# Expert weights of a two-layer MoE kernel: slots refilled in whole 2 MB transfers instead of half slots

**Profiler page.** One profiled execution on the slowest core, in us unless ns is written; L12 is line 12 of the kernel. 1 busy time (PEld: TensorE's weight loads), 2 busy tenths in 40 slices (PEclk: granted clock), 3 DMA queues, 4 the chain that ended last, 5 costly groups with the idle time before them and its releaser, 6 DMA issues.

```text
span 870.2 us, 9520 instructions
## 1 busy us (share of the span) xinstructions
PE 775.6 (89%) x3911; PEld 406.6 (47%) x3911; DVE 334.7 (38%) x608; ACT 195.6 (22%) x352; POOL 69.9 (8%) x101
## 2 busy tenths in 40 slices
PE   1699999999998899899999889876989999999982
PEld 0376676657656675424335342324542434334331
DVE  2252436658604756513223221224721323233213
ACT  3123224323203553202112011101410112111101
POOL 3100000000162541000000000001100000000000
PEclk9899999999998999999999999998999999999996
DMA  9967757707658857999999999999839999999991
GB/s 350 412 229 295 287 232 290 288 2 290 271 74 287 53 196 275 419 422 421 420 421 421 421 423 421 421 411 419 360 117 423 421 421 421 421 421 421 422 375 49
DMA packets 50046, 285.91 MB, mean 329 GB/s; under 512 B 5136, under 2 KB 6216, under 8 KB 19280
## 3 DMA queue, kind: packets, MB, share of 16 engines
q1 hardware_dynamic: 46720, 277.89, 78.5%
q0 software_dynamic: 3056, 6.81, 5.2%
q10 hardware_dynamic: 224, 0.57, 0.2%
HBM read 284.16 MB, written 1.07 MB: 328 GB/s over the span
## 4 chain that ended last, share of the span: by engine, by line
PE 62%; DMA 12%; SPq 10%; DVE 9%; issue 3%; ACT 2%; POOL 1%; ACTq 0%; POOLq 0%; DVEq 0%
PE bank L904 17%; PE bank L932 10%; SPq L518 10%; DMA sb_ring<-in_w_up 7%; PE bank L577 4%; PE bank L663 3%; PE bank L660 3%; PE bank L635 3%; PE bank L636 3%; PE bank L637 3%; DMA sb_mixer_arena<-in_rpb 3%; DMA sb_ring<-in_w_mod 2%; PE bank L885 2%; PE bank L886 2%; PE bank L946 2%
## 5 line engine op out<-in xcount | busy, mean ns | idle before, releaser
L904 PE MATMUL bank<-sb_ring,sb_gathered 128*64 128x512 f32 x512 | 142.3, 595 | 8.8 <-DMA sb_ring<-in_w_up 6.3
L904 PE MATMUL bank<-sb_ring_b,sb_gathered 128*64 128x512 f32 x512 | 142.2, 595 | 6.3 <-DMA sb_ring_b<-in_w_up 2.7
L904 PEld LDWEIGHTS bank<-sb_ring,sb_gathered 128*64 128x64 f32 x512 | 44.1, 137 | 80.0 <-issue 70.2
L904 PEld LDWEIGHTS bank<-sb_ring_b,sb_gathered 128*64 128x64 f32 x512 | 44.1, 137 | 76.2 <-issue 71.3
L932 PE MATMUL bank<-sb_ring,sb_moe_arena 128*64 128x512 f32 x256 | 74.2, 624 | 4.1 <-ACT sb_moe_arena L1267 4.1
L932 PE MATMUL bank<-sb_ring_b,sb_moe_arena 128*64 128x512 f32 x256 | 70.8, 595 | 2.8 <-ACT sb_moe_arena L1267 2.8
L1741 DVE TENSOR_TENSOR sb_moe_arena<-sb_moe_arena,bank 128x512 f32<-128x512 f32 x16 | 17.3, 1079 | 124.8 <-PE bank L904 124.8
L1755 DVE SCALAR_TENSOR_TENSOR sb_moe_arena<-bank,sb_moe_arena 128x512 f32<-128x512 f32 x32 | 22.6, 747 | 111.0 <-PE bank L932 111.0
L577 PE MATMUL bank<-sb_ring,sb_small 128*32 128x512 f32 x384 | 48.7, 633 | 15.1 <-DMA sb_ring<-in_w_mod 15.1
L663 PE MATMUL bank<-sb_mixer_arena,sb_ring 128*128 128x256 f32 (+1 forms) x192 | 57.1, 451 | 0.0
L1263 ACT ACTIVATE sb_moe_split<-sb_moe_arena 128x1024 fp32r<-128x1024 f32 x16 | 16.9, 1057 | 140.0 <-DVE sb_moe_arena L1755 140.0
(11 more groups left out here) (240 smaller groups left out, 1079.6 us busy)
## 6 DMA issues: line engine op xcount, KB each, us to landing
sb_ring<-in_w_mod SPq DMA_DIRECT2D x24, 2048.0 KB, 12.5
sb_ring_b<-in_w_gate SPq DMA_DIRECT2D x32, 1024.0 KB, 19.2
sb_ring_b<-in_w_up SPq DMA_DIRECT2D x32, 1024.0 KB, 20.3
sb_ring<-in_w_down SPq DMA_DIRECT2D x32, 1024.0 KB, 26.4
sb_ring<-in_w_gate SPq DMA_DIRECT2D x32, 1024.0 KB, 24.6
sb_ring_b<-in_w_down SPq DMA_DIRECT2D x32, 1024.0 KB, 24.8
sb_ring<-in_w_up SPq DMA_DIRECT2D x32, 1024.0 KB, 25.3
sb_ring<-in_w_in SPq DMA_DIRECT2D x8, 2048.0 KB, 17.6
```

Source lines behind the costliest of these rows:

```text
L904: last = mm(bank[64 * e:64 * e + 64, :], xT[:, k, at:at + 64], w[e][:, k * F:(k + 1) * F], start=k == 0, stop=k == KC - 1, tile_position=( ...
```

**Timings so far.**

| what | value |
|---|---|
| median of 3 runs | 873.37 us (871.11 to 876.05) |
| profiled execution, its own time | 872.05 us |
| profiled execution, span of the profile | 870.2 us |
| TensorE busy | 775.6 us, 89% |
| VectorE, ScalarE, GpSimd busy | 38%, 22%, 8% |
| bytes moved by DMA | 285.91 MB in 50,046 packets, 329 GB/s over the span |
| issues of expert weights | 32 each of six kinds, 1024 KB each, 19.2 to 26.4 us from issue to landing |
| first load of expert weights issued | 337.2 us |
| expert stages of layer 1 on TensorE | 365 to 585 us |
| expert stages of layer 2 on TensorE | 641 to 852 us |

**Reference program.**

```python
D_MODEL, SEQ, DEPTH, N_EXPERTS, TOP_K, D_EXPERT = 1024, 256, 2, 16, 2, 512

def grouped_moe(u, w_router, b_router, w_gate, w_up, w_down):
    ...
    gates = jnp.sum(jax.nn.one_hot(idx, N_EXPERTS, dtype=jnp.float32) * w_sel[..., None], axis=-2).astype(u.dtype)
    y = jnp.zeros_like(u)
    for e in range(N_EXPERTS):
        h = jax.nn.silu(u @ w_gate[e]) * (u @ w_up[e])
        y = y + gates[..., e:e + 1] * (h @ w_down[e])
    return y
```

**Change tried.** A matrix is loaded in halves only where `in_halves` says so: the first gate pair (matrices 0 and 1 of a layer), the up pair of the second pair of experts (8 and 9), and the last down pair (46 and 47). Every other matrix is one 2 MB transfer: it is issued when the old stage in its own slot is completely done, and TensorE waits for both matrices of a stage before its first matmul. The order of the loads by matrix is kept.

```diff
         def m_landed(m):
-            return 32 * sum(1 for x in range(m % MRING, m + 1, MRING) if x != M_POOL)
+            return sum(32 if in_halves(x) else 16 for x in range(m % MRING, m + 1, MRING) if x != M_POOL)
+
+        def in_halves(m):
+
+            r = m - (M_POOL + 1) * (m > M_POOL)
+            return r < 2 or MRING <= r < MRING + 2 or r >= M_LAYER - 2
...
+            def load_whole(m):
+
+                if m < MRING - RING:
+                    sp.wait_ge(y_done, 2 * NT)
+                elif m < MRING:
+                    sp.wait_ge(*used_a(N_MOE0 - MRING + m))
+                else:
+                    sp.wait_ge(*m_used(m - MRING))
+                l, pair, stage, half_ = m_what(m)
+                src = moe_src(l, stage, 2 * pair + half_)
+                sp.dma_start(as_rows(m_slot(m), src.shape[1]), src).then_inc(m_loaded[m % MRING], 16)
+
             def load_moe(m, part):
+
+                if not in_halves(m):
+                    if part == 0:
+                        for e in range(2):
+                            load_whole(m + e)
+                    return
...
             def landed_part(n, stage, part):
-                m = m_item(n, stage, part)
-                return m_loaded[m % MRING], m_landed(m)
+                m = m_item(n, stage, 0)
+                if in_halves(m):
+                    pe.wait_ge(m_loaded[(m + part) % MRING], m_landed(m + part))
+                elif part == 0:
+                    pe.wait_ge(m_loaded[m % MRING], m_landed(m))
+                    pe.wait_ge(m_loaded[(m + 1) % MRING], m_landed(m + 1))
...
                     if sems is MAIN and k % 4 == 0:
-                        pe.wait_ge(*landed_part(n, stage, k // 4))
+                        landed_part(n, stage, k // 4)
...
                     if sems is MAIN and q % 2 == 0:
-                        pe.wait_ge(*landed_part(n, "d", q // 2))
+                        landed_part(n, "d", q // 2)
```

**Outcome.** Slower: a run takes 0.61% more time than it did.

| | before | after |
|---|---|---|
| median, both kernels on the same chips | 871.34 us (868.83 to 876.05, 19 runs) | 878.24 us (872.63 to 880.58, 19 runs) |
| ratio after / before | | 1.0061, 95% interval 1.0045 to 1.0077 |
| span of the profiled execution | 870.2 us | 877.6 us |
| packets | 50,046 | 37,950 |
| bytes | 285.91 MB | 285.91 MB |

The account below looks back on a forecast made before the run. Weight transfers were taken to bound both expert layers. Tail 6.8 us plus gaps 2.2 us minus rate gain 5 us made 4 us slower, 877.0 us; range 869.5 to 884.

Parts of the forecast that it names:

- The transfers set the end of both layers: Both expert layers: per pair of experts TensorE needs about 26 us, the DMA engines 30 us for 12.6 MB; TensorE eventually waits.
- The tail: End of each layer: a whole up stage of about 7 us follows the last landing, not 3.65 us; 3.4 us more each.
- Gaps of 2.2 us at the start of layer 2: Early layer 2, after the full ring: refills released whole come later, leaving the DMA engines idle 0.8 and 1.4 us.
- the second gap: Early layer 2: a refill lasts until 665.8, its successor comes at the down stage's end near 667.2; 1.4 us idle.
- The rate: Full transfers, 425 us: 16 KB pieces instead of 8 KB give 427 GB/s, between no gain and 433; 5 us back.
- The sum: Whole kernel: 6.8 us tail plus 2.2 us gaps minus 5 us rate, 4 us slower, 877.0 us.
- The strongest way to the other side: Whole kernel: full 433 GB/s gives 10 us back or more and the gap is hidden, 870 us.

**Why the prediction was right.**

The main cause of the 0.6% is the coarser wait at the end of each layer. TensorE waits there for whole 2 MB matrices, and so has more left to compute when the last one lands. With the last pair of experts in halves again (gate, up and down), and all else as in the change, the ratio to the kernel before fell from 1.0061 to 0.9999: 5.4 us of 871 (uncertain by some 2 us, as each ratio is known to 0.16 or 0.18%), against 5.3 us for the whole loss. It was not the clock that gave this back: between the layers that kernel ran as slowly as the changed one, 58.3 against 58.8 us. The forecast was 877.0 us, made from a kernel at 873.4; measured were 878.24 us at the median and a ratio of 1.0061. The closeness of 877.0 to 878.24 is in part luck: the median before, of more runs, is 871.3 us, 2 us lower than the base of the forecast. Step by step:

- **The transfers set the end of both layers.** It held. In the full stretches the DMA share is 1.00 to 1.01, and the last up stage of each layer waits for a landing, 1.31 and 1.33 us in the kernel before, 0.65 and 0.63 us in the changed one.
- **The tail, 3.4 us a layer, 6.8 us in all.** It held. After the last landing of up weights the layer takes 17.37 and 17.34 us instead of 13.91 and 13.92, 6.9 us in sum, and putting the last pair in halves takes 5.4 us off the kernel. What the forecast did not see is that the tail is two stages deep. With only the last up pair in halves, the whole gate pair became the last landing, and gate and up behind it need 14.5 us at full clock, more than the 13.5 us that the kernel before took from its last gate half (561.43 to 574.92). In that run's profile they took 16.2 us in both layers, as part of the gate stage ran at the lower clock. It gave back 2.6 us only.
- **Gaps of 2.2 us at the start of layer 2.** The size held in the traces. A kernel with the new waits and the old 8 KB pieces ran at the old 421 GB/s and took 2.4 us more from the first gate stage to the last landing (198.90 against 196.50 us). With the refills that follow the first one in halves this stretch was 2.3 us shorter (195.08 against 197.39) and the dip to 305 GB/s was gone. In time that edit gave 0.12% alone, which is not clear of noise, 0.30% on top of the last up pair in halves (1.0031 to 1.0001), and 0.29% on top of the last pair in halves (0.9999 to 0.9970). But the second gap, forecast as 1.4 us, is not the coarser release alone. The forecast timed it by a down stage that took 8.78 us at a mean granted clock of 0.81 (658 to 667 us before), and the changed kernel has such a stage too. In the kernel with only the last pair in halves that stage took 7.09 us, and the refill that it releases came 9.6 us after the one before it instead of 11.3; by the rates of 665 to 675 us (360 and 419 GB/s, against 429 and 305) the transfers idled some 0.9 us there instead of 1.4, an estimate against the 427 GB/s of full stretches. No run varied that clock alone.
- **The rate, 427 GB/s, 5 us back.** The number held, but the way to it did not: it is luck. The forecast drew a line through the time of a 2 KB piece (85 ns) and an 8 KB piece (311 ns), read 606 ns for 16 KB off it, 433 GB/s, called that the upper bound, and took the middle between it and no gain. The line really gives some 613 ns, 427 GB/s, and the 16 KB piece takes 614 ns (16,384 bytes times 16 engines over 427 GB/s). So the line itself was right, the slip in reading it was made good by halving the gain, and by the forecast's own rule the correct line would have given 424 GB/s and half the gain. The rate does come from the piece: with 8 KB pieces at the same waits it is 421 GB/s, and that kernel took 4.2 us more. In the traces the rate is worth 3.2 us in layer 1 and 1.5 us in layer 2, 4.7 in sum. The step from 8 to 16 KB costs 303 ns for 8,192 bytes, 433 GB/s over the 16 engines by its slope alone. The Trainium skill, page "DMA: Bandwidth & Descriptors", section "Where 436 GB/s comes from", puts the ceiling of the 16 ports at 435.2 GB/s; the full stretches of 40 us stay below it here, at 426 to 429, and this slope lies 0.5% under it.
- **The sum, 4 us slower.** It came out a little low. Measured are 5.3 us (3.9 to 6.7 by the interval); the terms read from the traces give 6.9 + 2.4 - 4.7 = 4.6. The strongest way to the other side, the full 433 GB/s and a hidden gap, did not come about in either part; 433 GB/s rested on the misread line.
- **Not foreseen: the clock.** In the profiled pair the pooling mixer between the layers took 58.81 us instead of 56.15, with 32 matmuls at 7.91 instead of 5.59 us and a mean granted clock of 0.74 instead of 1.00 in 598 to 611 us. It makes up 2.7 of the 7.4 us of that pair; its share of the 5.3 us between the kernels is open. Whether the change causes it is open: in three kernels, two of them with whole transfers, the stretch took 56.15 to 56.23 us, in five others 57.1 to 59.9, each in one profile. The three ended layer 1 latest, at 585.18 us or after, the other five before. No run varied that time alone.

Layer 1 begins with the ring still filling and was forecast to get no gap. It held: the DMA share of 365 to 400 us is 1.01, and with the new waits and 8 KB pieces layer 1 took 234.27 us to its last landing, against 234.05 before.

**What to carry to other kernels.**

Where a stream of transfers sets the time, the grain of its waits cost next to nothing in the middle here (0.2 us in layer 1) and counted at its two ends: where the queue can run dry after a full buffer (2.4 us), and behind the last landing (6.9 us). Make pieces large in the middle, if the rate gains by it as here (1.4%), and keep the transfers small for as many stages before the end as the compute behind one landing is longer than the transfers behind it; here that was the whole last pair and not its last stage. That mix, with the refills after the full ring in halves as well, was the only one faster than the kernel before (0.9970). Undoing the granularity stage by stage moves the last wait up one stage each time, so look at which landing ends last after each step.

**What the runs showed of the hardware.**

- The size of the contiguous piece goes on paying beyond 8 KB: 386 GB/s at 2 KB, 421 at 8 KB, 427 at 16 KB, all with full engines on one core. The size of the transfer is not the cause: 2 MB transfers of 2 KB pieces ran at 386 and of 8 KB pieces at 422 (13 to 31 us of the kernel before), and 1 MB transfers of 8 KB pieces at 421. The Trainium skill, page "DMA: Bandwidth & Descriptors", section "Rules for kernel authors", asks for 128 partitions and at least 1 MiB a DMA; both sizes of transfer here meet that, and yet differ by 1.4%.
- Waits of TensorE of some 2.2 us for whole pairs of matrices were in several places followed by a stage of which a part ran at the lower of its two clocks, 1.2 GHz. In the changed kernel the last gate stages waited 2.23 and 2.24 us, and the first took 8.78 instead of 7.09 us; the mean granted clock was 0.77 in 556 to 561 us and 0.68 in 830 to 835 us. In the kernel before, whose last waits were 0.85 to 1.33 us, the last gate and up stages of both layers ran at full clock (3.65 us a half). The length of the wait does not decide it: three other stages of the changed kernel waited 2.33 or 2.34 us and took 7.09 us, and with the early refills and the last up in halves the last gate stage of layer 2 waited 2.24 us and took 7.09 us.
